# Expert jobs of a mixture layer, ranked on chip by their load and run in three sizes

### What does this kernel compute?

```python
def moe_swiglu(h, w_router, w_gate, w_up, w_down):
    ...
    logits = (xt @ w_router).astype(f32)
    top_v, top_i = lax.top_k(logits, TOP_K)          # TOP_K = 2, N_EXPERTS = 8
    wts = jax.nn.softmax(top_v, axis=-1)
    comb = jnp.einsum('tk,tke->te', wts, jax.nn.one_hot(top_i, N_EXPERTS, dtype=f32))
    y = jnp.zeros(xt.shape, f32)
    for e in range(N_EXPERTS):
        he = jax.nn.silu(xt @ w_gate[e]) * (xt @ w_up[e])
        y = y + comb[:, e:e + 1] * (he @ w_down[e])
    ...
```

### What was edited?

The kernel counts the tokens of each expert on GpSimd and ranks the experts by that number; expert 0 always has the first place, since its weights are on the way before the ranking is known. The jobs then run in the order of rank, and SyncE reads each job's expert from a table. Expert 0 and the third in rank get a job for 128 tokens in the form of before. The second in rank gets a job for 192 tokens: 128 in that form, and 64 more in plain fp32 on the raw weights, before the buffer is given back. The last five get jobs for 64 tokens in plain fp32 alone, with no splits: the left and the right half of the output columns go to rows 0 to 63 and 64 to 127 of a bank, so that the two matmuls use different halves of TensorE's columns, and a buffer is free once TensorE has read it. What does not fit goes to the counted loop as before. The rows of the tokens and their weights, worked out on VectorE before, are worked out on GpSimd.

```diff
-OVER = 4
+OVER = 5
 JOBS = EXPERTS + OVER
+HALF_JOBS = 5
+FULL_JOBS = EXPERTS - 1 - HALF_JOBS
+BIG = FULL_JOBS
+LOT = 64
+BIG_BLOCK = JOBS + 2
...
-        def for_jobs(eng, body):
-            with eng.Fori(0, EXPERTS) as j:
-                body(j)
+        def for_jobs(eng, job, half_job, first_units=None):
+            with eng.Fori(0, FULL_JOBS - 1) as j:
+                job(j, j, "full", "full")
+            job(FULL_JOBS - 1, FULL_JOBS - 1, "full", "big")
+            job(BIG, BIG, "big", "half")
+            with eng.Fori(0, HALF_JOBS) as k:
+                half_job(k + BIG + 1)
             eng.wait_ge(jobs_ready, 2)
             more = eng.value_load(tabi[0:1, 0:1], min_val=0, max_val=OVER)
             with eng.If(more > 0):
+                if first_units:
+                    first_units(EXPERTS, BIG + 1)
                 with eng.Fori(0, more) as k:
-                    body(k + EXPERTS)
+                    job(k + EXPERTS, k + BIG + 1, "full", "full")
             return more + EXPERTS
...
-                    if h == HALVES + 7:
+                    if h == HALVES + 24:
...
+            rest(0, 0)
+            sp.dma_start(x_raw_b, x_rows[P * BIG_BLOCK:P * BIG_BLOCK + LOT, :]).then_inc(x_raw_loaded, 16)
             sp.wait_ge(jobs_ready, 2)
             more = sp.value_load(tabi[0:1, 0:1], min_val=0, max_val=OVER)
-            for h in range(HALVES, NH):
-                load(EXPERTS - 1, h, EXPERTS - 1)
-                if h == HALVES + 3:
-                    store_y(EXPERTS - 1)
-                if h == HALVES + 7:
-                    load_x(EXPERTS - 1)
-            after = expert_of(0)
-            for h in range(HALVES):
-                load(EXPERTS, h, after)
+            first_halves(1, expert_of(1))
+            with sp.Fori(0, EXPERTS - 1) as k:
+                rest(k + 1, expert_of(k + 1))
+                first_halves(k + 2, expert_of(k + 2))
+            sp.wait_ge(y_ready, 2 * EXPERTS + 2)
+            for i in range(2):
+                sp.dma_start(y_rows[P * BIG_BLOCK:P * BIG_BLOCK + LOT, W * i:W * i + W], y_b[LOT * i:LOT * i + LOT, :])\
+                    .then_inc(y_last_stored, 16)
...
+            pool.wait_ge(routed, 1)
+            table_of_jobs()
+            rows_of_tokens()
...
+            experts_of_jobs()
+            weights_of_tokens()
...
+            def xg_hi(j, half, banks=(7, 2)):
 
                 act.wait_ge(gath_full, 2 * j + half + 1)
+                act.activation(xg_raw[:, 4 * half:4 * half + 4, :],
+                               bank[banks[half]][:, :].rearrange("q (k t) -> q k t", t=P)[:, :, 0:LOT], ACT.Copy)
                 act.activation(xg[0][:, 4 * half:4 * half + 4, :].rearrange("q a b -> q (a b)"),
-                               bank[7 if half == 0 else 2][:, :], ACT.Copy).then_inc(xg_hi_ready, 1)
+                               bank[banks[half]][:, :], ACT.Copy).then_inc(xg_hi_ready, 1)
...
+            def half_job(j):
+                for c in range(NCHK):
+                    act.wait_ge(raw_used, unit_count(j, last_unit("gate", c)))
+                    if c >= 2:
+                        act.wait_ge(h_act_ready, NCHK * j + c - 1)
+                    act.activation(g_act[:, c % 2, 0:256], bank[2 * (c % 2)][:, 0:256], ACT.Silu).then_inc(g_ready, 1)
+                for half in range(2):
+                    xg_hi(j + 1, half)
+                act.wait_ge(raw_used, unit_count(j, NU - 1))
+                y_copy(j, LOT)
...
+            PASSES = ((0, 0), (1, 0), (0, 1))
+            def hidden_lot(out, u, q):
+                w = [x[u % AHEAD].rearrange("p (k n) -> p k n", n=W) for x in (hi_slots, lo_slots)]
+                for k in range(2):
+                    for a, b in PASSES:
+                        ins = mm(out[:, :], xg[a][:, 2 * q + k, :], w[b][:, k, :], q == k == a == b == 0,
+                                 q == 3 and k == 1 and b == 1)
+                return ins
+            def hidden_pair(out, at, x, u, q):
+                w = raw_unit(u).rearrange("p (k n) -> p k n", n=W)
+                for k in range(2):
+                    for g in range(2):
+                        ins = mm(out[LOT * g:LOT * g + LOT, at:at + 256], x[:, 2 * q + k, :],
+                                 w[:, k, 256 * g:256 * g + 256], q == k == 0, q == 3 and k == 1)
+                return ins
+            def down_lot(u, c, q):
+                w = [x[u % AHEAD] for x in (hi_slots, lo_slots)]
+                for a, b in PASSES:
+                    for half in range(2):
+                        ins = mm(bank[4 + half][:, :], h_t[c % 2][a][:, P * q:P * q + P], w[b][:, W * half:W * half + W],
+                                 c == q == a == b == 0, c == NCHK - 1 and q == 3 and b == 1)
+                return ins
+            def down_pair(out, h, u, c, q):
+                at = P * (q % 2) + LOT * (q // 2)
+                for g in range(2):
+                    ins = mm(out[LOT * g:LOT * g + LOT, :], h[:, at:at + LOT], raw_unit(u)[:, W * g:W * g + W],
+                             c == q == 0, c == NCHK - 1 and q == 3)
+                return ins
...
+                    first = 4 * kinds.index((kind, c))
+                    out = bank[int(kind == "up") if big else 2 * (c % 2) + (kind == "up")]
+                    for q in range(3):
+                        ready(first + q)
+                        hidden_lot(out, first + q, q).then_inc(early_units_used, 1)
+                    if big:
+                        ready(first + 3)
+                        pe.wait_ge(xg_b_ready, 1)
+                        for q in range(4):
+                            hidden_pair(bank[2], 256 * (kind == "up"), xg_b, first + q, q).then_inc(raw_used, 1)
+                    ready(first + 3)
+                    hidden_lot(out, first + 3, 3).then_inc(full, 1)
...
+            def half_job(j):
+                def loaded_unit(u):
+                    if u % 2 == 0:
+                        pe.wait_ge(half_loaded[u // 2 % HALVES], loaded_count(j, u // 2))
+                def hidden(kind, c):
+                    for q in range(4):
+                        u = 4 * kinds.index((kind, c)) + q
+                        loaded_unit(u)
+                        hidden_pair(bank[2 * (c % 2) + (kind == "up")], 0, xg_raw, u, q).then_inc(raw_used, 1)
+                def turn_h(c):
+                    pe.wait_ge(h_act_ready, NCHK * j + c + 1)
+                    if c:
+                        pe.wait_ge(ht_lo_ready, NCHK * j + c)
+                    for q in range(2):
+                        ins = pe.transpose(bank[6][:, P * q:P * q + P], h_act[:, c % 2, P * q:P * q + P], ident[:, :])
+                    ins.then_inc(ht_full, 1)
+                def down(c):
+                    pe.wait_ge(ht_lo_ready, NCHK * j + c + 1)
+                    for q in range(4):
+                        u = 4 * kinds.index(("down", c)) + q
+                        loaded_unit(u)
+                        down_pair(bank[4], h_raw[c % 2], u, c, q).then_inc(raw_used, 1)
+                pe.wait_ge(xg_lo_ready, 2 * j + 2)
+                hidden("gate", 0)
+                hidden("up", 0)
+                for c in range(1, NCHK):
+                    if c == 1:
+                        pe.wait_ge(y_ready, 2 * j + 2)
+                    else:
+                        pe.wait_ge(h_act_ready, NCHK * j + c - 1)
+                    hidden("gate", c)
+                    turn_h(c - 1)
+                    hidden("up", c)
+                    down(c - 1)
+                turn_x(j + 1, (7, 2))
+                turn_h(NCHK - 1)
+                down(NCHK - 1)
```

More of the change, by code:

```diff
@@ L321, in hybrid_trunk @@
         over_pos = view(10440, 16)
[L322 to L325, removed]
         lot_expert = view(10496, 16)
-        over_tmp = view(10512, 16)
-        tabf = view(10532, 8)
         tmp24 = view(10544, 3, EXPERTS)
-        lot_jump = view(10568, EXPERTS)
+        best = view(10976, 3, EXPERTS)
+        rank_a = view(10576, EXPERTS, EXPERTS)
+        rank_b = view(10640, EXPERTS, EXPERTS)
+        tokens_of = view(10704, EXPERTS)
+        rank_key = view(10712, EXPERTS)
+        rank = view(10720, EXPERTS)
+        is_big = view(10728, EXPERTS)
+        job_of = view(10736, EXPERTS)
+        room = view(10744, EXPERTS)
+        jump_big = view(10752, EXPERTS)
+        jump_over = view(10760, EXPERTS)
+        first_row = view(10768, EXPERTS)
+        over_run = [view(10776 + 16 * i, 16) for i in range(2)]
+        expert_no = view(10808, EXPERTS)
+        over_lot = view(10816, OVER, 2 * EXPERTS)
+        lot_no = view(10896, OVER)
+        past_room = view(10904, 3, EXPERTS)
+        past_lot = view(10928, 3, EXPERTS)
+        tmp8 = view(10952, EXPERTS)
+        tabf = view(10960, 16)
+        x_raw_b = view(3072, D, rows=LOT)
+        xg_raw = shaped(fT_flat[:, 0:512], (KT, LOT))
+        xg_b = shaped(fT_flat[:, 512:1024], (KT, LOT))
+        h_raw = [fT_flat[:, 1024 + 256 * i:1280 + 256 * i] for i in range(2)]
```

(148 more changed lines are left out.)

231 lines of the change are left out of this document (134 added, 97 removed).

### What does the profiler show before the change?

One profiled execution on the slowest core, in us unless ns is written; L12 is line 12 of the kernel. 1 busy time (PEld: TensorE's weight loads), 2 busy tenths in 40 slices (PEclk: granted clock), 3 DMA queues, 4 the chain that ended last, 5 costly groups with the idle time before them and its releaser, 6 DMA issues.

```text
span 1789.5 us, 27167 instructions
## 1 busy us (share of the span) xinstructions
PE 1689.6 (94%) x9199; PEld 1418.9 (79%) x9199; DVE 1398.7 (78%) x1635; ACT 1202.6 (67%) x1507; POOL 116.7 (7%) x159
## 2 busy tenths in 40 slices
PE   6988999999779898999999999999999999999994
PEld 3867789988657767888888888888888888888884
DVE  3564454583668647999989999999999999999996
ACT  3623355403464747888888888888888888888885
POOL 1042000000022003400000000000000000000001
PEclk8998899999888998999999999999999999999997
DMA  9662555436342559999999999999999999999995
GB/s 362 256 246 92 230 196 189 159 130 257 130 196 95 210 217 392 422 399 372 389 362 405 375 370 403 363 396 370 364 417 376 366 398 361 397 383 358 394 380 190
DMA packets 72868, 553.21 MB, mean 309 GB/s; under 512 B 8256, under 2 KB 8527, under 8 KB 15328
## 3 DMA queue, kind: packets, MB, share of 16 engines
q1 hardware_dynamic: 69186, 538.54, 77.2%
q0 software_dynamic: 3072, 12.54, 1.9%
q10 hardware_dynamic: 542, 1.20, 0.2%
HBM read 530.74 MB, written 21.53 MB: 309 GB/s over the span
## 4 chain that ended last, share of the span: by engine, by line
PE 64%; DVE 2%; ACT 1%; issue 1%; DMA 1%; POOL 0%; DVEq 0%; SPq 0%; ACTq 0%
PE bank L1954 62%; PE bank L2428 2%; PE bank L2407 0%; DMA fT<-y_rows,row_i 0%; DVE hT L1778 0%; DVE hT L1784 0%; DVE arena L1935 0%; ACT plain_lo L1126 0%; DMA y_rows<-arena 0%; DVE arena L1927 0%; ACT arena L1236 0%; DVE arena L1937 0%; DVE w_lo L469 0%; POOL arena L843 0%; DVE plain_parts L1758 0%
## 5 line engine op out<-in xcount | busy, mean ns | idle before, releaser
L1954 PE MATMUL bank<-w_hi,parts 128*128 128x512 f32 x3024 | 897.3, 391 | 1.5 <-DVE parts L1876 1.5
L516 DVE TENSOR_TENSOR w_lo<-ring,w_hi 128x1024 fp32r<-128x1024 f32 x654 | 785.3, 1222 | 56.9 <-ACT w_hi L511 18.6
L511 ACT ACTIVATE w_hi<-ring 128x1024 fp32r<-128x1024 f32 x654 | 690.5, 1061 | 154.7 <-PE bank L1954 154.6
L1954 PEld LDWEIGHTS bank<-w_hi,parts 128*128 128x128 f32 x3024 | 563.1, 188 | 115.8 <-issue 1.7
L1954 PE MATMUL bank<-w_lo,parts 128*128 128x512 f32 x1512 | 548.4, 390 | 0.0
L1954 PE MATMUL bank<-parts,w_hi 128*128 128x264 f32 x1600 | 312.3, 297 | 24.2 <-DVE parts L1353 24.2
L1954 PEld LDWEIGHTS bank<-w_lo,parts 128*128 128x128 f32 x1512 | 283.8, 188 | 60.0
L1954 PEld LDWEIGHTS bank<-parts,w_hi 128*128 128x128 f32 x1600 | 261.0, 199 | 35.1 <-issue 23.0
L1954 PE MATMUL bank<-parts,w_lo 128*128 128x264 f32 x800 | 234.1, 293 | 0.0
L469 DVE TENSOR_TENSOR w_lo<-ring,w_hi 128x2048 fp32r<-128x2048 f32 x50 | 114.6, 2297 | 141.9 <-ACT w_hi L463 141.8
L1954 PEld LDWEIGHTS bank<-parts,w_lo 128*128 128x128 f32 x800 | 158.2, 198 | 0.0
(11 more groups left out here) (416 smaller groups left out, 1230.2 us busy)
## 6 DMA issues: line engine op xcount, KB each, us to landing
ring<-in_expert_rows_dram SPq DMA_DIRECT2D x330, 1024.0 KB, 7.1
ring<-in_dense_rows_dram SPq DMA_DIRECT2D x48, 2048.0 KB, 8.0
hT<-in_expert_rows_dram SPq DMA_DIRECT2D x55, 1024.0 KB, 7.2
ring<-in_dense_rows_dram SPq DMA_DIRECT2D x8, 1408.0 KB, 6.2
x_rows<-arena SPq DMA_DIRECT2D x1, 7168.0 KB, 27.4
y_rows<-arena SPq DMA_DIRECT2D x10, 512.0 KB, 7.7
arena<-x_rows SPq DMA_DIRECT2D x9, 512.0 KB, 7.9
ring<-in_dense_rows_dram SPq DMA_DIRECT2D x2, 1024.0 KB, 4.9
```

The lines of the kernel that those rows point to most:

```text
L511: act.activation(hi_slots[u % AHEAD], raw_unit(u), ACT.Copy).then_inc(hi_ready, 1)
L516: dve.tensor_tensor(lo_slots[u % AHEAD], raw_unit(u), hi_slots[u % AHEAD].bitcast(F32), ALU.subtract).then_inc(lo_ready, 1)
L1954: return pe.matmul(out, lhsT, rhs, start=start, stop=stop, skip_group_check=True)
```

### How fast was the old version?

| what | value |
|---|---|
| median time, 3 runs | 1793.31 us (1790.28 to 1793.37) |
| span of the profiled execution (no separate time of it is on record) | 1789.5 us |
| mean granted TensorE clock | 0.962 |
| TensorE matmul busy | 1689.6 us (94%) |
| VectorE busy | 1398.7 us (78%) |
| ScalarE busy | 1202.6 us (67%) |
| read from memory | 530.74 MB |
| pieces of expert weights loaded | 330 + 55 = 385, which is 9 x 42 + 7 |

### What was expected?

TensorE was taken to bound the expert stage, nine jobs in 1063 us; 2 x 118 + 210 + 5 x 106 - 17 + 5 = 964 us saves 99, so 1793 - 99 = 1694 us. Predicted: 1698 us, range 1665 to 1750.

### Did it help?

Run time went down by 4.5%.

The changed kernel takes 1709.95 us (median of 4 runs, 1706.69 to 1714.52) against 1791.8 us for the kernel before, now the median of 4 runs as well: a ratio of 0.9545 with a 95% interval of 0.9527 to 0.9563, or 82 us less. The forecast was 1698 us with a range of 1665 to 1750.

What follows compares the result with a forecast made beforehand.

Steps and rivals of the forecast that it cites:

- The stage is paced by TensorE, not by the transfers: Expert stage before the change: TensorE busy throughout, 118 us a job, while a job's transfers need 106 us at 416 GB/s.
- Two halves side by side overlap by 1.5 to 2: 64-token jobs: two column groups overlap 1.5 to 2 times, so 672 instructions of 256 columns take 73 to 98 us.
- The five jobs become bound by transfers at 106 us: Last five jobs: TensorE's work falls below the 106 us that a job's 44 MB need at 416 GB/s.
- the pieces fetched ahead: During the 192-token job the ring fills with weights, which saves the next job 17 us.
- The 192-token job takes about 210 us: Expert stage: 64 tokens' work added to a 118 us job makes it the longest, about 210 us with stalls.
- The ranking on GpSimd fits within the first job: GpSimd chain of 57 steps takes 45 us and the table 12 us more, within the first job; 5 us allowed.
- That one expert might still overflow: Expert stage: a ninth job of 118 us with first splits exposed, about 1815 us; chance of slower 0.08.
- The end of the kernel stays as it was: After the last job: the prediction makes no claim and its sum has no term for the end.
- the nine jobs of before: Expert stage before the change: nine jobs by the matmul count, 1063 us in all.
- A lower clock had been feared: 64-token jobs: a lower clock in their gaps would pull the time towards the range's upper end, 1750 us.

### Why was the prediction right?

The main cause of the 82 us is that five of the eight jobs changed from TensorE's pace to that of the transfers. Before, each job took 118.5 us, with TensorE busy through; now each of the five takes 106.8 us, which is its 45.1 MB at 422 GB/s. With this part of the change alone, and nine passes over the weights kept, the kernel took 1732.2 us, 60 us less than before (five times the 11.7 us of a job are 58). The other 21 us come from the ninth pass that the 192-token job saves: with it alone, and the five jobs in the old form, the kernel took 1770.8 us. What makes it possible is that two 64-token matmuls on different halves of TensorE's columns run at the same time: with both halves put on the same columns the kernel took 1933.5 us, 142 us more than before.

1. *The stage is paced by TensorE, not by the transfers.* Right. The old form's job has a period of 118.5 us in every trace that runs it, with the transfers at 376 to 399 GB/s from 800 us on; the same queue delivers 422 GB/s in the 64-token jobs. By the Trainium skill, "HBM Reference", section "Specifications (TRN2)", a core that streams alone measures about 425 GB/s; the trace agrees with 422.

2. *Two halves side by side overlap by 1.5 to 2, so a 64-token job needs 73 to 98 us of TensorE.* Right, at the good end: 0.110 us for an instruction of 256 columns where nothing is waited for and 0.221 us when both go to the same columns, a factor of 2.0, and 672 x 0.110 = 74 us. The Trainium skill, "TensorEngine Tiling (Array Packing)", section "Theoretical Speedup", allows up to a factor of two where a dimension is at most 64; the trace agrees. In the jobs themselves, where the work comes piece by piece as the weights land, TensorE was busy 84 us a job (422 us for five), transposes included, still below 106.

3. *The five jobs become bound by transfers at 106 us.* Right (106.8). Two errors nearly cancelled, by luck: the forecast took 44 MB at 416 GB/s, a rate 1.4% too low, and left out the tokens and results that every job also moves, 2.4% more bytes. For the whole stretch it took 5 x 106 - 17 = 513 us, and 527.4 were measured: 5 x 106.8 are 534, the last matmul ends some 2.5 us after the last piece has landed (issued at 1645.0, 15.1 us to landing by the median, TensorE done at 1662.6), and so, by what is left over, the pieces fetched ahead brought about 9 us and not 17.

4. *The 192-token job takes about 210 us.* Right: 206.9 us, with TensorE busy 204.3 and the transfers at 215 GB/s. It replaces a job of 118.5 us and a ninth one of 118.5 us, a gain of 30 us on TensorE, of which 21 us were left when it was the only part of the change (1770.8 us, with the five jobs in the old form). The other 9 went to splits that start afresh behind it and to a longer end, some 5 us each in that run's trace.

5. *The ranking on GpSimd fits within the first job.* Right, and the 5 us allowed for it were not needed: the last chunk of gate and up of the second job starts 118.57 us after that of the first (910.61 and 792.04 us), and the table was ready at 743 us, 40 us before it was read.

6. *That one expert might still overflow* was the strongest way to a slower time. It didn't happen: 343 = 8 x 42 + 7 pieces of weights were loaded, which is eight jobs. No row read from the kernel before told that, so here the forecast was a bet that came off.

7. *The end of the kernel stays as it was.* The prediction doesn't say so, but its sum has no term for it. This is the term that was missing from the sum, which came to 1694 us where 1710 were measured. From the last copy of results to the end it took 43.7 us instead of 29.4. In the kernel before, where TensorE was the slower side, the last of the seven pieces fetched for a job that doesn't come was issued 8.6 us ahead of the last store and landed within 6.7 us, and the store took 2.6 us from issue to landing. Now the transfers are the slower side: a piece takes 15 us to land, the last one is issued 7.5 us ahead of the store, and the store queued behind what was left of these 7.3 MB, 11.1 us from issue to landing. With those loads left out it took 2.8 us and the kernel 1697.7 us. About 5 us more go to two further small stores and to a pause of 5.25 us in SyncE at the jump over the loop that is no longer run.

The balance: 14 us at the end and 14 us in the 64-token jobs came on top of the sum, and three other terms gave back 3 to 5 us each: the 192-token job (207 us, not 210), the ranking (nothing, not 5) and the nine jobs of before (1066 us by their period of 118.5, not 1063). That the sum missed by 16 us and not by 28 is luck. So the causes and the pace of each kind of job were right, and the one step that the forecast did not have is the end of the kernel. The forecast of 1698 us stands 4 us above its own sum, for which it gives no reason.

### What carries over to other kernels?

When a stage is bound by TensorE at a pace just above that of its transfers, cutting TensorE's work pays only down to the transfers' time, 118.5 to 106.8 us a job here, so the bytes of every stream in the stage belong in the sum, small ones too. Plain fp32 for 64 tokens was cheap here because two halves of the output lay on different columns of TensorE (0.110 us for an instruction of 256 columns and not 0.221), and it freed the two engines that split the operands (40 and 25 us busy of 527). When a stage turns from compute-bound to transfer-bound, look at what is fetched ahead at its end and not used: it stands in front of the last store.

### What did the runs show of the hardware that was not expected?

- TensorE's granted clock stayed at 1.00 (2.4 GHz) through the 64-token jobs though TensorE idled a fifth of the time, in gaps of up to 1.9 us before a piece of weights. A lower clock had been feared and was not seen.
- The flag by which a matmul starts a sum covers the bank's other columns in its rows too. With a flag on each of two interleaved sums in one bank the left halves lacked their first product; with one flag for both, the only difference, the sums were whole. The two runs show that the flag decides; that the first product is what goes missing is worked out from the order of the matmuls. The Trainium skill, "PSUM — Partial Sum Buffer", section "The four PSUM rules", says that the first matmul of a sum clears the marks of the whole bank over the rows that it writes; these two runs agree with it.
- Where the counted loop isn't entered, SyncE, TensorE and ScalarE pause at the jump over it: in the changed kernel, with the queue full, for 5.25, 5.29 and 5.53 us. On SyncE's chain it was 2.99 us in the run without the unused loads, and 2.90 us in the run with the five jobs in the old form, whose unused loads had landed. The kernel before and the run without the 192-token job, which entered the loop, show no such pause on that chain. That it is the fetch of instructions from behind the loop was not tried.
